# Encoder layer with a two-level mixture of experts: second gate in column groups, later weights for expert 1, ten y tiles in flight, earlier last statistics

### What is the reference?

```python
mod = silu(c) @ w_ada + b_ada                      # sh1, sc1, g1, sh2, sc2, g2, one row per sequence
h = x * (1 + sc1) + sh1
x = layer_norm(ALPHA * x + g1 * token_mixer(h), ln1_g, ln1_b)
h = x * (1 + sc2) + sh2
g_idx = argmax(h @ w_route_group + b)              # one group of 4
e_id  = top_k(expert logits of that group, 2)      # two of its 8 experts
y = sum over the two: w * (silu(h @ Wg[e]) * (h @ Wu[e])) @ Wd[e]
out = layer_norm(ALPHA * x + g2 * y, ln2_g, ln2_b)
```

### What was edited?

Four things are changed.

- The second gate goes from 16 matmuls of two columns by 512 to 32 of two columns by 256, four of them in different column groups of the same bank; all are done before the last ranking, ScalarE copies four quarter rows before the tables, and short runs of warming matmuls stand where pieces of the gate stood. Four of the eight turns of index tables run after the first `gate_up`, in banks of their own, and VectorE prepares their input after it has transposed the first block.
- The loads of expert 1's weights wait for the first and second gather.
- Ten tiles of y are in flight, not four, with one semaphore for two tiles from tile 3 on.
- The last statistics on ScalarE come ahead of its copies; tile 10 is scaled by VectorE, not by TensorE, and SyncE's queue stores tiles 10 and 11.

Semaphores of the spatial weights are merged as well.

```diff
-F_SLOTS = 4
+F_SLOTS = 10
+Y_GROUP = (0, 1, 2, 3, 3, 4, 4, 5, 5, 6, 6, 7)
-PE_TILES = (NT - 4, NT - 3, NT - 2)
+PE_TILES = (NT - 4, NT - 3)
...
+        def turn_bank(n):
+            return {6: 1, 7: 5}.get(n, 4 + n % 2 * 2)
...
-            for c in range(4):
-                load_gu(1, c)
+            sp.wait_ge(gathered[0], 16)
+            load_gu(1, 0)
+            load_gu(1, 1)
+            sp.wait_ge(gathered[1], 16)
+            load_gu(1, 2)
+            load_gu(1, 3)
             load_dn(1)
...
+            for t in range(NT - 2, NT):
+                q = 0 if t < SEQ_TILES[0][1] else 1
+                for b in range(2 if t == NT - 1 else 1):
+                    sp.wait_ge(S["f_ready"], t - len(PE_TILES) + 1 + b)
+                    c = slice(512 * b, 512 * (b + 1)) if t == NT - 1 else slice(0, D)
+                    sp.dma_start(y_out[q][bass.ds((t - SEQ_TILES[q][0]) * P, P), c], fin[t][:, c]).then_inc(S["f_stored"], 16)
+            sp.wait_ge(S["f_stored"], 16 * (NT + 1))
...
             act.wait_ge(S["h2_ready"], NT)
+            act.wait_ge(S["g2_made"], 1)
+            for g in range(NQ):
+                nc.scalar.activation(g2_rows[0:2, g * DQ:(g + 1) * DQ], ps[0][g * RB:g * RB + 2, 0:DQ], ACT.Copy).then_inc(S["g2_row"], 1)
...
-                if t - 2 in PE_TILES:
-                    f_copy(t - 2)
-            f_copy(NT - 2)
-            for b in range(2):
-                act.wait_ge(S["f_ready"], NT - len(PE_TILES) + b)
-                f_store(NT - 1, 512 * b, 512 * (b + 1))
-            act.wait_ge(S["f_stored"], 16 * (NT + 1))
+            for t in PE_TILES:
+                f_copy(t)
...
             turn_x(0, 0, 1)
-            table_out(table_s, 4, float(NQ))
+            dve.wait_ge(S["x1_ready"], NT)
+            dve.wait_ge(S["w_act"], 1)
+            (the five operations that make tab_r, moved from ahead of turn_x)
...
             nv.tensor_scalar(f_varr[:, NT - 1:NT], f_sqsum[:, NT - 1:NT], 1.0 / D, EPS, ALU.mult, ALU.add).then_inc(S["f_stats"], 1)
+            f_scale(NT - 2)
             f_gain(NT - 1)
...
-                for n in range(n0, n1):
-                    b, k = n // KD, n % KD
-                    last = mm(ps[b][0:2, :], c_cols[:, k, :], g2_raw[b][:, k, :], start=k == 0, stop=k == KD - 1)
+                for k in range(n0, n1):
+                    for g in range(NQ):
+                        last = mm(ps[0][g * RB:g * RB + 2, 0:DQ], c_cols[:, k, :], g2_raw[g // 2][:, k, g % 2 * DQ:(g % 2 + 1) * DQ], start=k == 0, stop=k == KD - 1)
...
             pick(4)
-            g2_part(5, 8)
+            g2_part(2, KD)
             rank(5)
...
-            g2_part(10, 13)
             turn(2)
             turn(3)
-            g2_part(13, 16)
-            pe.wait_ge(S["list_dve"], 6)
-            turn(4)
-            turn(5)
-            warm(3, 10)
+            warm(1, 6)
...
             gate_up(0, 0, 1)
-            for n in (2 * NQ - 2, 2 * NQ - 1):
+            pe.wait_ge(S["list_dve"], 6)
+            for n in range(NQ, 2 * NQ):
                 turn(n)
...
-                pe.wait_ge(y_loaded[slot], 32 * (t // F_SLOTS + 1))
+                pe.wait_ge(y_loaded[Y_GROUP[t]], 32 * Y_GROUP.count(Y_GROUP[t]))
```

More of the change, by code:

```diff
@@ L332, in encoder @@
         r = Region(W0)
-        y0 = [r.take(f"y0_{s}", [P, D]) for s in range(F_SLOTS)]
-        y1 = [r.take(f"y1_{s}", [P, D]) for s in range(F_SLOTS)]
+        low = F_SLOTS // 2
+        y0 = [r.take(f"y0_{s}", [P, D]) for s in range(low)]
+        y1 = [r.take(f"y1_{s}", [P, D]) for s in range(low)]
         squares = r.take("squares", [P, D])
@@ L339, in encoder @@
         bias_l = r.take("bias_l", [1, D], F32R)
+        y0 += [r.take(f"y0_{s}", [P, D]) for s in range(low, F_SLOTS)]
+        y1 += [r.take(f"y1_{s}", [P, D]) for s in range(low, F_SLOTS)]
+        assert r.at <= W0 + 96 * KB
         r = Region(V0 + 4 * KB * N_EARLY)
@@ L384, in encoder @@
             "c_loaded rows_loaded small_loaded sp_rows_loaded wsp_loaded ident_made c_silu cT_made c_ready mod_init"
-            " colsT_made cols_ready wspT_made wspT_ready rowsum_made rowsum_ready off_made off_ready"
+            " colsT_made cols_ready spw_made spw_ready"
             " edge_iota spl_ones"
@@ L409, in encoder @@
         gu_loaded = [[sem(f"gu_loaded{s}_{c}") for c in range(3)] for s in range(RING)]
-        y_loaded = [sem(f"y_loaded{s}") for s in range(F_SLOTS)]
+        y_loaded = [sem(f"y_loaded{s}") for s in range(Y_GROUP[-1] + 1)]
         x1_loaded = sem("x1_loaded")
@@ L658, in _ @@
                     sp.wait_ge(S["y_summed"], 2 * (t - F_SLOTS + 1))
-                sp.dma_start(y0[s][:], y_d[bass.ds(t * P, P), :]).then_inc(y_loaded[s], 16)
-                sp.dma_start(y1[s][:], y_d[bass.ds(T + t * P, P), :]).then_inc(y_loaded[s], 16)
+                sp.dma_start(y0[s][:], y_d[bass.ds(t * P, P), :]).then_inc(y_loaded[Y_GROUP[t]], 16)
+                sp.dma_start(y1[s][:], y_d[bass.ds(T + t * P, P), :]).then_inc(y_loaded[Y_GROUP[t]], 16)
+            for t in range(NT - 2, NT):
[5 more added lines that the diff above has]
+            sp.wait_ge(S["f_stored"], 16 * (NT + 1))
         @block.gpsimd
@@ L898, in _ @@
             copy_p(0, 1)
[L899 to L902, removed]
+            act.wait_ge(S["spw_made"], 1)
+            nc.scalar.activation(w_spT[:], ps[4][:].rearrange("p (h q) -> p h q", h=HEADS), ACT.Copy).then_inc(S["spw_ready"], 1)
+            act.wait_ge(S["spw_made"], 2)
+            nc.scalar.activation(sp_r[0:1, :], ps[5][0:1, :], ACT.Copy, scale=-2.0).then_inc(S["spw_ready"], 1)
             for i in range(1, NP):
@@ L909, in _ @@
                 if i == 1:
-                    act.wait_ge(S["off_made"], 1)
-                    nc.scalar.activation(s_off[:], ps[4][:].rearrange("p (h q) -> p h q", h=HEADS), ACT.Copy).then_inc(S["off_ready"], 1)
+                    act.wait_ge(S["spw_made"], 3)
+                    nc.scalar.activation(s_off[:], ps[4][:].rearrange("p (h q) -> p h q", h=HEADS), ACT.Copy).then_inc(S["spw_ready"], 1)
                 gelu_u(i, 1)
@@ L982, in table_out @@
                 act.wait_ge(S["turned"], n + 2)
-                nc.scalar.activation(table_part(t, n % NQ), ps[6][:, 0:COLS], ACT.Identity, scale=at, bias=gcol[:, 0:1]).then_inc(S["w_act"], 1)
+                nc.scalar.activation(table_part(t, n % NQ), ps[turn_bank(n)][:, 0:COLS], ACT.Identity, scale=at, bias=gcol[:, 0:1]).then_inc(S["w_act"], 1)
             table_out(table_g, 1, -float(NQ))
@@ L990, in _ @@
             nc.scalar.activation(spare[:], half_neg[0:1, :], ACT.Silu)
-            act.wait_ge(S["g2_made"], 1)
-            for b in range(2):
-                nc.scalar.activation(g2_rows[0:2, b * AW:(b + 1) * AW], ps[b][0:2, :], ACT.Copy).then_inc(S["g2_row"], 1)
             def silu(i):
@@ L1007, in _ @@
             quads = act.value_load(block_n[0:1, 2:3], min_val=NE // SLOTS, max_val=(MAXBLK + SLOTS - 1) // SLOTS)
+            silu(0)
             table_out(table_s, 5, float(NQ))
-            silu(0)
             table_out(table_s, 7, float(NQ))
@@ L1030, in _, with f_store @@
             make_diag(N_DIAG, NT)
-            def f_store(t, lo=0, hi=D):
+            def f_store(t):
                 q = 0 if t < SEQ_TILES[0][1] else 1
-                nc.scalar.dma_start(y_out[q][bass.ds((t - SEQ_TILES[q][0]) * P, P), lo:hi], fin[t][:, lo:hi]).then_inc(S["f_stored"], 16)
+                nc.scalar.dma_start(y_out[q][bass.ds((t - SEQ_TILES[q][0]) * P, P), :], fin[t][:]).then_inc(S["f_stored"], 16)
             def f_copy(t):
@@ L1176, in gate_u @@
             def gate_u(i):
-                dve.wait_ge(S["off_ready"], 1)
+                dve.wait_ge(S["spw_ready"], 3)
                 dve.wait_ge(S["s_made"], i + 1)
@@ L1447, in table_out @@
                 dve.wait_ge(S["turned"], n + 2)
-                nv.tensor_scalar(table_part(t, n % NQ), ps[4][:, 0:COLS], at, gcol[:, 0:1], ALU.mult, ALU.add).then_inc(S["tab_ready"], 1)
+                nv.tensor_scalar(table_part(t, n % NQ), ps[turn_bank(n)][:, 0:COLS], at, gcol[:, 0:1], ALU.mult, ALU.add).then_inc(S["tab_ready"], 1)
             st.done(nv.tensor_copy(table_g[:, COLS32:], gcol[:]))
@@ L1461, in _ @@
             table_out(table_g, 2, -float(NQ))
[L1463 to L1469, removed]
             def turn_x(i, u, turn):
@@ L1512, in _ @@
             turn_x(0, 0, 1)
-            table_out(table_s, 4, float(NQ))
+            dve.wait_ge(S["x1_ready"], NT)
+            dve.wait_ge(S["w_act"], 1)
+            st.done(nv.tensor_scalar(tab_u[:], ps[7][:, 0:COLS], 0.0, float(T), ALU.is_lt, ALU.mult))
+            st.done(nv.tensor_scalar(table_s[:, COLS32:], gcol[:], NQ * NO_ROW, None, ALU.add))
+            step(nv.tensor_scalar(tab_r[:], ps[7][:, 0:COLS], 0.0, NO_ROW, ALU.is_equal, ALU.mult))
+            step(nv.tensor_tensor(tab_u[:], tab_u[:], tab_v[:], ALU.subtract))
+            nv.tensor_tensor(tab_r[:], tab_u[:], tab_r[:], ALU.add).then_inc(S["list_dve"], 1)
```

(40 more changed lines are left out.)

### Where does the old version spend its time?

One profiled execution on the slowest core, in us unless ns is written; L12 is line 12 of the kernel. 1 busy time (PEld: TensorE's weight loads), 2 busy tenths in 40 slices (PEclk: granted clock), 3 DMA queues, 4 the chain that ended last, 5 costly groups with the idle time before them and its releaser, 6 DMA issues.

```text
span 1150.5 us, 36942 instructions
## 1 busy us (share of the span) xinstructions
PE 1123.2 (98%) x15108; PEld 798.1 (69%) x15109; DVE 574.4 (50%) x1510; ACT 179.3 (16%) x386; POOL 364.7 (32%) x574
## 2 busy tenths in 40 slices
PE   8999999999999999899999999999999999999998
PEld 7889999998878876266666666666666666666743
DVE  3555355356899999733333333333333333333376
ACT  3331111113122221120000000000000000000334
POOL 0043321001000000044444454444444444444322
PEclk9999999999989999899999999999999999999999
DMA  9964231025422357989999778999979999299995
GB/s 302 327 186 148 81 106 38 19 71 155 159 110 111 111 183 273 388 342 411 412 373 414 317 276 323 413 416 412 409 289 413 410 414 413 83 411 415 355 376 241
DMA packets 105346, 319.40 MB, mean 278 GB/s; under 512 B 14475, under 2 KB 46363, under 8 KB 88902
## 3 DMA queue, kind: packets, MB, share of 16 engines
q1 hardware_dynamic: 90934, 287.04, 65.4%
q0 software_dynamic: 12480, 25.23, 6.0%
q10 hardware_dynamic: 1872, 6.29, 1.4%
HBM read 289.63 MB, written 33.61 MB: 281 GB/s over the span
## 4 chain that ended last, share of the span: by engine, by line
PE 56%; DMA 2%; DVE 2%; issue 1%; ACT 0%; SPq 0%; POOLq 0%; DVEq 0%; ACTq 0%
PE bank L1937 34%; PE bank L1947 17%; PE bank L1997 1%; PE bank L1998 1%; DMA y<-y_rows 1%; PE bank L1901 1%; PE bank L1847 1%; PE bank L2010 1%; DMA y_rows<-y_sb,s_idx 0%; DVE pick_v L1378 0%; PE bank L1574 0%; DVE h L1312 0%; PE bank L2004 0%; PE bank L2005 0%; DVE pick_in L1374 0%
## 5 line engine op out<-in xcount | busy, mean ns | idle before, releaser
L1937 PE MATMUL bank<-gu,xT 128*32 128x256 f32 x7168 | 408.1, 379 | 3.5 <-issue 3.5
L1937 PEld LDWEIGHTS bank<-gu,xT 128*32 128x32 f32 x7168 | 241.8, 110 | 150.6 <-issue 9.0
L1947 PE MATMUL bank<-dn,aT 128*32 128x256 f32 x3584 | 214.6, 379 | 1.5 <-DVE aT L1484 1.5
L1947 PEld LDWEIGHTS bank<-dn,aT 128*32 128x32 f32 x3584 | 121.7, 110 | 73.3 <-DVE aT L1484 1.9
L1476 DVE STREAM_TRANSPOSE xT<-xg 128x256 f32<-128x256 f32 x113 | 50.3, 445 | 237.2 <-PE bank L1937 237.2
L744 POOL DMA_INDIRECT xg<-h_rows,g_idx x116 | 131.2, 1131 | 118.2 <-POOL g_idx L741 95.6
L756 POOL DMA_INDIRECT y_rows<-y_sb,s_idx x112 | 114.5, 1022 | 112.6 <-POOL s_idx L752 98.8
L999 ACT ACTIVATE act_s<-bank 128x128 f32<-128x128 f32 x112 | 31.1, 278 | 552.0 <-PE bank L1937 552.0
L1591 PE MATMUL bank<-hT_h,win_h 128*128 128x256 f32 x384 | 110.0, 286 | 2.2 <-ACT z2T L867 1.1
L1592 PE MATMUL bank<-hT_l,win_h 128*128 128x256 f32 x384 | 107.2, 279 | 0.0
L1593 PE MATMUL bank<-hT_h,win_l 128*128 128x256 f32 x384 | 107.2, 279 | 0.0
(11 more groups left out here) (288 smaller groups left out, 1322.0 us busy)
## 6 DMA issues: line engine op xcount, KB each, us to landing
gu<-in_w_gate_up SPq DMA_DIRECT2D x128, 1024.0 KB, 13.4
dn<-in_w_down SPq DMA_DIRECT2D x64, 1024.0 KB
y<-y_rows SPq DMA_DIRECT2D x24, 512.0 KB, 6.9
ada_raw<-in_w_ada SPq DMA_DIRECT2D x20, 512.0 KB, 7.9
ada_raw<-in_w_ada SPq DMA_DIRECT2D x10, 1024.0 KB, 5.9
win_raw<-in_w_in SPq DMA_DIRECT2D x8, 768.0 KB, 9.1
h_rows<-h SPq DMA_DIRECT2D x12, 512.0 KB, 2.6
fin<-x_rows SPq DMA_DIRECT2D x12, 512.0 KB
```

Source lines behind the costliest of these rows:

```text
L1937: last = mm(ps[2][g * RB:(g + 1) * RB, 0:2 * HQ], xT[:, k * RB:(k + 1) * RB], cols[:, g], start=k == 0, stop=k == KD - 1)
L1947: last = mm(ps[3][g * RB:(g + 1) * RB, 0:DQ], aT[:, k * RB:(k + 1) * RB], dn[s][:, k, g * DQ:(g + 1) * DQ], start=k == 0, stop=k == KE - 1)
```

### What were the times without the change?

| what | value |
|---|---|
| time, median of 3 runs (lowest to highest) | 1148.65 us (1147.9 to 1149.03) |
| time of the profiled execution | 1152.29 us |
| its span in the profile | 1150.5 us |
| TensorE busy | 1123.2 us (98%) |
| VectorE busy | 574.4 us (50%) |
| ScalarE busy | 179.3 us (16%) |
| GpSimd busy | 364.7 us (32%) |
| matmuls of `gate_up` (L1937) | 408.1 us |
| matmuls of `down` (L1947) | 214.6 us |
| 512 KB store of h, issue to landing | 2.6 us (median) |
| 1 MB expert weight load, issue to landing | 13.4 us (median) |
| granted TensorE clock, 470 to 480 and 480 to 490 us | 0.85 and 0.81 of full |
| the same, 490 to 500 us | 1.00 |

### What happened to the run time?

New time over old: 1.0047, so close to no change.

The changed kernel takes 1156.13 us (median of 5, 1155.17 to 1156.87) beside 1149.03 us of the kernel before on the same chip (median of 5): the ratio, estimated from the single runs, is 1.0047, 95% interval 1.0029 to 1.0065 (the two medians alone give 1.0062), so it is slower, by less than 1%. The forecast was 1137.7 us. The two profiled executions have spans of 1150.5 and 1155.2 us, and what follows accounts for those 4.7 us; the profiled execution of the kernel before was one of its longer ones (1152.29 us), so 2.4 of the 7.1 us between the medians don't show in these two traces.

A forecast was written before the change was run, and what follows sets the result against it. The prediction took TensorE to bound the expert stage and ScalarE's serial copies, statistics and stores to set the end: 1148.65 - 6 (start) - 5 (end) = 1137.7 us, range 1134 to 1143.

The forecast's parts named there:

- the other two terms: Experts' start, first block earlier: 6 us; kernel's end, earlier statistics and stores, deeper y loads: 5 us.
- What the first block gains is kept as long as weights arrive in time.: Expert stage: TensorE bounds it, so the first block's earlier start carries through if weights come in time; 6 us counted.
- the strongest way to the other side: First experts: expert 1's weights, begun some 15 us later, come late, the ring never catches up; about 1153 us; slower 0.04.
- The second block comes near 492 us; 6 us gained.: Start of the experts: second block near 492 instead of 499.05, 7 us; 6 us counted because of TensorE's clock.
- its allowance of 3.7 us for the clock: First expert block: thinner TensorE work may leave its clock at the low level, taking back up to 3.7 us.
- Statistics, stores and deeper loads give 5 us at the end.: Kernel's end: statistics at 1137, last issue near 1143, deeper y loads remove a 0.8 us TensorE wait; 5 us counted.

### Why was the prediction wrong?

**What decided the time.** The change makes the loads of expert 1's weights wait for the first two gathers (the indirect loads of the first two blocks' rows). The weight stream then stands nearly idle (73 GB/s from 470 to 480 us, where it had moved 406), 5.1 MB or 12.3 us of transfer are missing by 510 us, and TensorE waits when the lateness reaches experts 4 and 5, in blocks begun at 547 and 565 us: 12 us lost. Both directions were run. With only these two waits taken out of the changed kernel, it took 1146.39 us beside 1149.78 of the kernel before; with only these two waits put into the kernel before, it took 1158.46 us. The 1146.39 us lie above the forecast's upper bound of 1143 all the same, as the other two terms, 6 us at the start and 5 at the end, were also too large.

**"What the first block gains is kept as long as weights arrive in time."** This step failed: the sum put the later weights at nothing. The condition was stated and its failure named as the strongest way to the other side, with 1153 us, but "slower" was given a chance of 4%, and no number said how much slack the weights had. TensorE showed no wait for weights before the change, but no wait is not slack. In the kernel before the DMA engines were already full (0.99 to 1.03 of their time) from 470 to 500 us and again from 510 to 590, and 6.3 MB an expert take 15.2 us at 413 GB/s, while an expert of two blocks keeps TensorE for 10.4 us and one of three for 15.5. Experts 0 to 2 have three blocks each, experts 3 and 4 two. So the stream gains only 0.3 us on each of the first three experts and loses 4.8 on each of the next two; what carries these is the lead from the loads during routing, and a hole of 12 us in it could not be refilled before them. After the seven blocks of expert 5 the queue is free again (four issues take 2 us from 604 us on), but what TensorE had lost stayed lost. The wait came at experts 4 and 5, not at the first experts as the forecast's own way to 1153 us had it.

**"The second block comes near 492 us; 6 us gained."** With the gate's pieces and two turns of tables out of the way the first block was to start earlier, and the second with it. The mechanism was right, the size too large: 494.97 for 499.05, so 4.1 us. Of the 3.0 us missing against 492, 2.2 are the first gather's issue, later than before instead of unchanged; the remaining 0.8 lie between that issue and the first block, whose input is transposed by 485.93 while the change's own warming matmuls hold TensorE until 487.46. The prediction took the gate's pieces for an obstacle only (they went from 17.8 to 5.8 us, for 4 estimated), and its allowance of 3.7 us for the clock was laid on the first block, which ran at full speed (3.66 us as before). The pieces had kept TensorE active during routing: with them gone the granted clock from 460 to 470 us is 0.50 of full, the 1.2 GHz level, after idle stretches of 2.8 and 2.6 us that ended at 454 and 462 us, where it had been 1.00; the last routing's 16 matmul records take 3.63 us for 1.97, and VectorE waits 2.1 us for them. The Trainium skill, "TensorE: Matmul & The Clock Gate", Part 1, says that the slow clock is the default and activity releases it; the trace agrees with its 0.50. With warming matmuls put back around routing, and the waits away, the clock there came up to 0.66 and routing up to the gather took 31.0 us instead of 32.2 (29.7 before the change); the time, 1145.68 for 1146.39 us, doesn't settle what that is worth. The low clock did come in the experts where the waits were away: the second block's matmuls, after 1.75 us of idling, took 5.01 us instead of 3.66.

**The waits themselves.** They do what they do for the gathers: VectorE takes up the second gather 4.25 us after its issue with them and 7.0 us without (6.6 with the first wait alone). That is worth 1.8 us at the start of the second block and, with the clock, 3.2 us at the third, against 12 us of weights. The Trainium skill, "DMA: Bandwidth & Descriptors", section "Issuing engines are not separate DMA queues", says that transfers of all issuing engines run on the same 16 DMA engines and interleave; the two durations agree.

**"Statistics, stores and deeper loads give 5 us at the end."** Right in direction, 3.3 us in size. The last issue of a store comes 4.1 us earlier, counted from the first sum of y, close to what was forecast. But the span ends 3.7 us after that issue, for 2.8 us before; the last store is now a whole tile of ScalarE's, behind its copies, and no half tile, which probably is why. The ten tiles in flight, which were to take away a wait of 0.8 us, show no gain: from the first sum of y to the first bias matmul it is 42.63 us before and 42.86 after. TensorE's weight loads still wait 2.6 us for y in all, for 3.3 before, and VectorE is busy all of the time from 1120 to 1140 us. This is read from the two traces; the parts of the end were not run apart. The end is most of what remains when the waits are taken out: that kernel is 3.4 us faster than the one before, and its last `down` ends only 0.6 us earlier.

### What carries over to other kernels?

A prefetch stream that shows no waiting consumer may still have no slack: add up its bytes against its rate over the stretch ahead, with the short consumers in it, before delaying its start, and count a hole in it as time to be paid where the next short consumers come. Stopping a stream that runs at full rate to speed up a small transfer can cost far more than it gives: here 12 us of TensorE's time for a gather taken up 2.7 us sooner. Filler work on TensorE between dependent steps can be what keeps its clock up, so removing it can have a price in the chain it sat in: here 2.2 us at the first gather's issue, by the trace.

### What did the runs show that was not expected?

- A backed-up queue shows at its issuer: four 1 MB loads take SyncE 10.5 to 11.8 us to issue instead of about 2, while a piece needs 24.7 us to land instead of 12.6. In the changed kernel such rows begin at 503.86 us, 46 us before TensorE's first long wait (549.9 us). They are no proof of a late stream: in the kernel before, four loads from 560.47 us on take 7.99 us to issue and 24.0 to land, and TensorE waits for none. A long row can also hold a wait between its issues: the changed kernel's row of expert 1 at 484.26 us lasts 9.88 us, 8.2 of them the wait for the second gather, while its single issues take 0.43 us at most.
- A starved TensorE pays twice: after waits of 4.33 and 3.59 us the next matmuls run slower (3.62 us for 32, and 3.15 us for a `down` of 1.91), at a granted clock of 0.57 to 0.58 from 554 to 558 us and 0.50 from 572 to 574; of 12.2 us lost, about 3.4 are of this kind.
